# Rotary queries of two heads in one tile, in a two-layer attention, pooling and convolution kernel

**Trace summary.** One profiled execution on the slowest core, in us unless ns is written; L12 is line 12 of the kernel. 1 busy time (PEld: TensorE's weight loads), 2 busy tenths in 40 slices (PEclk: granted clock), 3 DMA queues, 4 the chain that ended last, 5 costly groups with the idle time before them and its releaser, 6 DMA issues.

```text
span 482.6 us, 9280 instructions; the slowest of 8 cores (478.1 to 482.6 us)
## 1 busy us (share of the span) xinstructions
PE 445.2 (92%) x3004; PEld 238.7 (49%) x3004; DVE 315.7 (65%) x515; ACT 254.0 (53%) x393; POOL 101.0 (21%) x198
## 2 busy tenths in 40 slices
PE   1779979999999899999999899999998999999991
PEld 0224545545443456565554345644443566665680
DVE  2359118857575988897436718657575999895476
ACT  3500067431427877886337966131337888885351
POOL 0630020611517122223400000000424122221000
PEclk9989979999999999999999999999999999999996
DMA  6999999997459999999799544234059999998036
GB/s 166 246 171 171 168 182 174 160 191 121 68 88 133 184 193 197 179 188 191 99 155 170 113 88 87 50 103 89 0 91 150 172 185 182 187 179 149 1 131 219
DMA packets 118943, 69.66 MB, mean 144 GB/s; under 512 B 104412, under 2 KB 107100, under 8 KB 117232
## 3 DMA queue, kind: packets, MB, share of 16 engines
q0 software_dynamic: 11760, 32.29, 42.3%
q1 hardware_dynamic: 107136, 36.77, 38.4%
HBM read 69.35 MB, written 6.82 MB: 158 GB/s over the span
## 4 chain that ended last, share of the span: by engine, by line
PE 67%; DMA 16%; DVE 4%; SPq 4%; issue 3%; ACT 2%; POOL 2%; DVEq 0%; ACTq 0%; POOLq 0%
PE psS L470 17%; DMA ring<-w_in 12%; PE psO L614 7%; PE psS L627 7%; PE psS L588 6%; PE psS L593 6%; PE psO L470 5%; PE psS L547 3%; SPq L1522 3%; DMA work<-work 2%; DMA xT_s<-xT 2%; PE psS L500 2%; PE psS L539 2%; PE psS L326 1%; DVE xT_s L1209 1%
## 5 line engine op out<-in xcount | busy, mean ns | idle before, releaser
L1165 DVE TENSOR_SCALAR_CACHE_REDUCE work<-psS 128x1536 f32<-128x1536 f32 x64 | 111.9, 1755 | 18.7 <-PE psS L593 8.4
L470 PE MATMUL psS<-hT,ring 128*128 128x512 bf16 x432 | 102.2, 385 | 1.6 <-DMA ring<-w_in 1.6
L833 ACT ACTIVATE work<-work,lowest 128x1536 bf16<-128x1536 f32 x52 | 81.4, 1568 | 5.4 <-DVE work L1165 5.0
L588 PE MATMUL psS<-knT,qnT 128*128 128x512 bf16 x192 | 72.8, 379 | 4.0 <-ACT hT L823 1.9
L593 PE MATMUL psS<-krall,qrT 68*128 68x512 bf16 x192 | 73.0, 380 | 0.0
L470 PEld LDWEIGHTS psS<-hT,ring 128*128 128x128 bf16 x432 | 41.6, 99 | 51.5 <-issue 5.5
L614 PE MATMUL psO<-work,hT 128*128 128x256 bf16 x384 | 47.1, 273 | 1.4 <-DMA work<-work 1.2
L614 PEld LDWEIGHTS psO<-work,hT 128*128 128x128 bf16 x384 | 37.0, 97 | 14.3 <-issue 4.4
L627 PE MATMUL psS<-mixT,ring 128*128 128x512 bf16 x176 | 39.6, 380 | 0.1
L1408 POOL TENSOR_TENSOR work<-work,mixT 128x256 f32<-128x256 f32 x32 | 21.5, 671 | 78.7 <-ACT work L840 78.7
L790 ACT ACTIVATE mixT<-psS,bias 128x512 bf16<-128x512 f32 x13 | 8.5, 689 | 49.0 <-DVE bias L928 39.4
(11 more groups left out here) (204 smaller groups left out, 696.1 us busy)
## 6 DMA issues: line engine op xcount, KB each, us to landing
ring<-w_in POOLq DMA_DIRECT2D x9, 1024.0 KB, 16.5
xT_s<-xT SPq DMA_DIRECT2D x8, 512.0 KB, 10.3
ring<-w_out POOLq DMA_DIRECT2D x4, 1024.0 KB, 9.8
work<-w_mod POOLq DMA_DIRECT2D x13, 256.0 KB, 10.3
mslot<-w_mod POOLq DMA_DIRECT2D x13, 256.0 KB, 14.3
ring<-w_in POOLq DMA_DIRECT2D x4, 512.0 KB, 11.0
ckvT_out<-work SPq DMA_DIRECT2D x4, 512.0 KB, 5.1
ring<-w_mod POOLq DMA_DIRECT2D x8, 256.0 KB, 11.6
```

Of the source, the lines that this page charges most:

```text
L470: ins = e.matmul(psG[b], slot[:, k * w + off:k * w + off + 128], hT[:, k, hsl(half)], start=(k == 0), stop=(k == 7))
L588: e.matmul(psG[b], qnT[h][:, t * 128:(t + 1) * 128], knT[h][:, c * 512:(c + 1) * 512], start=True, stop=False)
L833: e.activation(out=prob[u % 5], in_=ssb[u % 2], func=AF.Exp, scale=-1.0, bias=lowest[:, u % 4:u % 4 + 1], accum_out=sums[:, u % 4:u % 4 + ...
L1165: e.tensor_scalar(out=ssb[u % 2], in0=psS[u % 2][:, :], scalar1=1.0, scalar2=None, op0=ALU.mult, op1=ALU.min, accum_out=lowest[:, u % 4:u ...
```

**Old kernel.**

| what | value |
|---|---|
| time, median of 3 runs | 486.22 us (485.52 to 487.28) |
| the profiled execution: its time, its span on the slowest core | 484.19 us, 482.6 us |
| spans of the eight cores | 478.1 to 482.6 us |
| mean granted TensorE clock of the cores | 0.977 to 0.986 |
| busy TensorE, VectorE, ScalarE, GpSimd | 92%, 65%, 53%, 21% |
| the chain that ended last: TensorE, DMA, VectorE | 67%, 16%, 4% |

**Task.**

```python
def apply_rope(x, cos, sin):
    x32 = x.astype(jnp.float32)
    x1, x2 = x32[..., :AXIS_DIM], x32[..., AXIS_DIM:]          # AXIS_DIM = 32
    return jnp.concatenate([x1 * cos - x2 * sin, x2 * cos + x1 * sin], axis=-1).astype(x.dtype)

h = rmsnorm(x, g_norm) * (1.0 + scale[:, None]) + shift[:, None]
cq, ckv_raw, kr, g_mla, px, g_pool, cb, cc, ch, g_conv = jnp.split(h @ w_in, offs, axis=-1)
q = (rmsnorm(cq, g_q) @ w_uq).reshape(B, L, MLA_HEADS, QK_DIM)  # 4 heads, 128 + 64
q_nope, q_rope = q[..., :NOPE_DIM], q[..., NOPE_DIM:]
q_rope = apply_rope(q_rope, cos[:, None], sin[:, None])
kr = apply_rope(kr, cos, sin)
kv = (rmsnorm(ckv_raw, g_kv) with the cached latents @ w_ukv)
attn = mla_attention(q_nope, q_rope, k_nope, kr_all, v)
y = x + gate[:, None] * (concatenate([silu(g_mla) * attn, silu(g_pool) * pool, silu(g_conv) * conv]) @ w_out)
```

**Change tried.** One `qr` tile now holds the rotary queries of two heads: first halves of both, then second halves of both, 32 partitions each. Columns of `w_uq` that were there twice are gone (1,024 columns to 768), and `qr` tiles fall from 8 to 4 a layer. VectorE multiplies the whole tile by the cosine (128 partitions), and twice reads 64 partitions of PSUM crosswise for the product with the sine; then it makes two sums of 32 partitions for each head. The key's tile goes the same way, its halves stored twice: three products and two sums in place of two and one. The table `cs` has cosine and sine on all 128 partitions, twice its size, in one load. A separate buffer takes one of the later pieces of `w_mod` that lay in `wq`, and the waits for the last `qr` name the new last tile and the last `qn`.

```diff
@@ -97,7 +97,11 @@
...
         h, half = i // 4, i // 2 % 2
-        prep.append(("qn" if i % 2 == 0 else "qr", h, half))
+        if i % 2 == 0:
+            prep.append(("qn", h, half))
+        elif h % 2 == 0:
+            prep.append(("qr", h // 2, half))
         if i % 2 == 1:
@@ -218,10 +222,10 @@
...
     din("xT", (D, T)); din("cvec", (128, 8)); din("ctx_ckvT", (DEPTH, 256, 512)); din("ctx_krT", (DEPTH, 64, 512))
-    din("maskq", (4, T)); din("maskk", (4, NKEY)); din("cs", (128, T)); din("poolA", (128, 2176))
+    din("maskq", (4, T)); din("maskk", (4, NKEY)); din("cs", (128, 2, T)); din("poolA", (128, 2176))
     din("convfix", (128, 1)); din("ident", (128, 128))
     din("w_mod", (DEPTH, 24, 128, 1024)); din("b_modT", (128, DEPTH, 24)); din("g_normT", (128, DEPTH, 8))
-    din("w_in", (DEPTH, 128, 8 * IN_W)); din("g_qT", (128, DEPTH, 3)); din("w_uq", (DEPTH, 128, 3072))
+    din("w_in", (DEPTH, 128, 8 * IN_W)); din("g_qT", (128, DEPTH, 3)); din("w_uq", (DEPTH, 128, 2304))
     din("g_kvT", (128, DEPTH, 2)); din("w_ukv", (DEPTH, 128, 2048)); din("pool_w", (DEPTH, 4, 64, 64))
@@ -243,10 +247,11 @@
...
         pwpad = [sb("pwpad%d" % i, (128, 4, 128), BF) for i in range(DEPTH)]
-        cs = sb("cs_s", (128, T), F32)
-        wq = sb("wq", (128, 3, 1024), BF)
+        cs = sb("cs_s", (128, 2, T), F32)
+        wq = sb("wq", (128, 3, 768), BF)
         wkv = sb("wkv", (128, 2, 1024), BF)
         mslot = [sb("mslot%d" % i, (128, 1024), BF) for i in range(3)]
+        mextra = sb("mextra", (128, 1024), BF)
         ones = sb("ones", (128, 128), BF)
@@ -280,7 +285,7 @@
...
         rs = [work[:, W_RS + i * 1024:W_RS + (i + 1) * 1024] for i in range(2)]
-        ropeA, ropeB = work[0:64, W_ROPE:W_ROPE + 512], work[0:64, W_ROPE + 512:W_ROPE + 1024]
+        ropeA, ropeB = work[:, W_ROPE:W_ROPE + 512], work[:, W_ROPE + 512:W_ROPE + 1024]
@@ -295,7 +300,8 @@
...
         mlate = [t[:, :] for t in mslot] + [work[:, i * 512:(i + 1) * 512].bitcast(BF) for i in range(5)]
-        mramp = [[wq[:, i, 0:1024] for i in range(3)] +
+        wqflat = wq[:, :, :].rearrange("p k n -> p (k n)")
+        mramp = [[wqflat[:, 0:1024], wqflat[:, 1024:2048], mextra[:, :]] +
                  [ring[win_slot(l, 5)][:, i * 1024:(i + 1) * 1024] for i in range(4)] for l in range(DEPTH)]
@@ -828,7 +834,7 @@
...
                                ("rec", l, (u - 4) // 2) if u > 3 else ("rec", l - 1, 15) if l else None,
-                               ("pool", l, 1, 3), ("qr", l, 3, 1), ("st", l, 0)):
+                               ("pool", l, 1, 3), ("qr", l, 1, 1), ("qn", l, 3, 1), ("st", l, 0)):
                     e.wait_ge(s, v)
@@ -960,25 +966,29 @@
...
-            def rope(tile, half, out, made, shift=None):
+            def rope(tile, half, outs, shift=None):
...
                     e.wait_ge(s, v)
-                roped.append(made)
-                for out1, rows, name in ((ropeA, slice(0, 64), "a"), (ropeB, slice(64, 128), "b")):
-                    free = [("free", tile)] if name == "b" else []
+                roped.append(outs[-1][2])
+                for out1, rows, i, part in ((ropeA, slice(0, 128), 0, "a"), (ropeB[0:64, :], slice(64, 128), 1, "b"),
+                                            (ropeB[64:128, :], slice(0, 64), 1, "c")):
+                    made = [("rope part", tile, part)] + ([("free", tile)] if part == "c" else [])
                     if shift is None:
-                        e.tensor_tensor(out=out1, in0=ps[rows, :], in1=cs[rows, hsl(half)],
-                                        op=ALU.mult).then_inc(sig("d_rope", made + (name,), *free), 1)
+                        e.tensor_tensor(out=out1, in0=ps[rows, :], in1=cs[rows, i, hsl(half)],
+                                        op=ALU.mult).then_inc(sig("d_rope", *made), 1)
                     else:
-                        e.scalar_tensor_tensor(out=out1, in0=ps[rows, :], scalar=shift[rows, :], in1=cs[rows, hsl(half)],
-                                               op0=ALU.add, op1=ALU.mult).then_inc(
-                            sig("d_rope", made + (name,), *free), 1)
-                for s, v in at("dve", made + ("b",)):
-                    e.wait_ge(s, v)
-                e.tensor_tensor(out=out, in0=ropeA, in1=ropeB, op=ALU.add).then_inc(sig("d_rope", made), 1)
+                        e.scalar_tensor_tensor(out=out1, in0=ps[rows, :], scalar=shift[rows, :], in1=cs[rows, i, hsl(half)],
+                                               op0=ALU.add, op1=ALU.mult).then_inc(sig("d_rope", *made), 1)
+                for s, v in at("dve", ("rope part", tile, "c")):
+                    e.wait_ge(s, v)
+                for out, r, made in outs:
+                    for low, r1 in ((0, r), (32, 64 + r)):
+                        e.tensor_tensor(out=out[low:low + 32, :], in0=ropeA[r1:r1 + 32, :], in1=ropeB[r1:r1 + 32, :],
+                                        op=ALU.add).then_inc(sig("d_rope", made), 1)
@@ -986,7 +996,7 @@
...
                 i = BIAS["kr", 0]
-                rope(tile, half, krT[:, hsl(half)], ("kr out", l, half), None if l else bias[:, i:i + 1])
+                rope(tile, half, [(krT[:, hsl(half)], 0, ("kr out", l, half))], None if l else bias[:, i:i + 1])
                 for s, v in at("dve", ("kr out", l, half), ("S", l - 1, NU - 1) if l else None):
@@ -1110,10 +1120,11 @@
...
                 else:
-                    _, h, half = tile
+                    _, pair, half = tile
                     for s, v in at("dve", ("S", l - 1, NU - 1) if l else None):
                         e.wait_ge(s, v)
-                    rope(name, half, qrT[h][0:64, hsl(half)], ("qr out", l, h, half))
+                    rope(name, half, [(qrT[h][0:64, hsl(half)], 32 * (h % 2), ("qr out", l, h, half))
+                                      for h in (2 * pair, 2 * pair + 1)])
@@ -1312,7 +1323,7 @@
...
-                for s, v in at("pool", ("qr", l, 3, 1), ("win used", l, 5)):
+                for s, v in at("pool", ("qr", l, 1, 1), ("qn", l, 3, 1), ("win used", l, 5)):
                     e.wait_ge(s, v)
@@ -1502,7 +1513,7 @@
...
                 e.wait_ge(s, v)
-            e.dma_start(out=cs[:, :], in_=dr["cs"][:, :]).then_inc(sig("cs", "cs", by=16), 16)
+            e.dma_start(out=cs[:, :, :], in_=dr["cs"][:, :, :]).then_inc(sig("cs", "cs", by=16), 16)
             for l in range(DEPTH):
@@ -1580,11 +1591,11 @@
...
         cos, sin = np.cos(ang).astype(np.float32), np.sin(ang).astype(np.float32)
-    cs = np.zeros((128, L), np.float32)
-    cs[0:32] = cos.T
-    cs[32:64] = cos.T
-    cs[64:96] = -sin.T
-    cs[96:128] = sin.T
+    cs = np.zeros((128, 2, L), np.float32)
+    for r in range(0, 128, 32):
+        cs[r:r + 32, 0] = cos.T
+        cs[r:r + 32, 1] = sin.T if r < 64 else -sin.T
     return cs
@@ -1592,17 +1603,18 @@
     cut = lambda a, n: list(range(a, a + n))
-    cols = cut(0, 640) + cut(704, 384) + cut(640, 64) + cut(672, 32) + cut(640, 32) + cut(1088, 384) + cut(2496, 256)
+    cols = cut(0, 640) + cut(704, 384) + 2 * cut(640, 32) + 2 * cut(672, 32) + cut(1088, 384) + cut(2496, 256)
     cols += cut(1984, 128) + cut(2240, 128) + cut(1728, 128) + cut(1472, 256)
...
     cols = [h * 192 + i for h in range(4) for i in range(128)]
-    for h in range(4):
-        r = h * 192 + 128
-        cols += list(range(r, r + 64)) + list(range(r + 32, r + 64)) + list(range(r, r + 32))
+    for h in (0, 2):
+        for r in (h * 192 + 128, h * 192 + 320, h * 192 + 160, h * 192 + 352):
+            cols += list(range(r, r + 32))
     return cols
```

**Effect.** Change in run time: +1.4%.

The kernel became slower: 492.92 us median of 4 runs (492.57 to 493.70), against 486.56 us for the kernel before, a ratio of 1.0143 (95% interval 1.0112 to 1.0175). The profiled execution took 493.12 us, with spans of 487.7 to 491.5 us.

A forecast was written before the change was run, and what follows sets the result against it. TensorE, busy without a gap, was taken to bound both stretches where the rotary queries are made. From 486.2 us, 5.2 saved and 1.0 of waiting added gave 482.0 us, between 479.5 and 485.5.

The forecast's parts named there:

- TensorE is spared 5.2 us: Rotary query stretches, both layers: four query tiles fewer in each, at 0.65 us a tile, take 5.2 us off TensorE.
- VectorE's added work was given 1 us: Layer 0, behind key and norms: pooling inputs read up to 2.8 us later, delaying a bank; 1 us of waiting allowed.
- Its count: Rotary work per layer: query operations from 24 to 28, the two key tiles' from 6 to 10; 5.6 us more altogether.
- the price of a sum: VectorE's rotary sums: each estimated at 0.70 us, like a product over 512 columns, whatever its partitions.
- VectorE at some 80% of the stretch: Query stretches: VectorE works about 41 us of 51.4 and 37 of 48.4, still below TensorE.
- The rival: the doubled table lands late: Key's first product, at 72.17 us: table lands only at 81.1, time near 488 us; held unlikely, slower overall 0.10.

**Why the prediction was wrong.**

**The main cause: which PSUM bank a far tile gets.** The forecast was 482.0 us, and 492.92 was measured. The prediction took the change to act only in the stretch where the queries are made. But the four tiles that each layer loses also counted in the rotation of PSUM banks, and the output tiles behind attention draw from that rotation. The first of them moved from bank 1 in both layers to banks 3 and 5, which hold the last scores. TensorE then waited 2.0 us in each layer for VectorE to read them. Behind ten of the sixteen waits (eight cores, two layers) its granted clock also fell from 1.00 to 0.50 (from 2.4 to 1.2 GHz) for part of the next microseconds. Together that cost 3.7 to 7.1 us by core. With one line that moves the rotation on by the four missing places at the end of each layer's stage the changed kernel went from 1.0143 to 0.9984 of the time before; with the same line, which there moves it to the wrong banks, the old kernel went to 1.0101. By these two runs the phase costs 5 to 8 us. It is the cause of the slowdown, and no term of the prediction's sum had it.

**TensorE is spared 5.2 us.** This was right. A tile still takes 0.81 us from the first matmul to the end of the third, and the stage of layer 1 became 2.2 us shorter of 2.6 expected. With VectorE's rotary work cut, and tile order and banks as before, the kernel took 0.9877 of the time before, or 6 us less, and each layer's stage was 2.6 us shorter in the median of the cores: the gain is there when nothing else takes it.

**VectorE's added work was given 1 us.** Its count was right (16 instructions more, 531 after 515) and so was the price of a sum (0.70 us on 32 partitions as on 64). The step from there failed: VectorE at some 80% of the stretch was taken to be hidden. In the trace VectorE takes its work in order: a `qn` tile whose matmuls were over at 97.56 us was read only at 99.94, behind the lump of rotary work that began at 94.86. The Trainium skill says the same of its queue (strictly first in, first out: "TensorE: Matmul & The Clock Gate", section "Architectural detail: the array is 16× 32×32, not 1× 128×128"). So a lump of 4.95 us stands in front of every read behind it, and a tile's bank is not free before its read. In layer 0 on core 4 TensorE waited 1.9 us behind the key and the norms and 1.5 us behind the convolution, which GpSimd has to gate before ScalarE's next read may start; the 2.6 us of this stage went there. The lumps and the convolution can be seen in the timeline of VectorE and GpSimd, before and then after:

```profile
116.22 0.74 DVE L1075 TENSOR_SCALAR work<-work,conv_wT_s 128x1024 f32<-128x1024 f32 x1
...
119.39 1.41 DVE L973 TENSOR_TENSOR work<-psS,cs_s 64x512 f32<-64x512 f32 x2 [0.56 <-PE psS L547]
...
124.06 2.35 POOL L1415 TENSOR_TENSOR work<-work 128x1024 f32<-128x1024 f32 x1 [1.86 <-DVE work L1087]
```

```profile
122.33 0.75 DVE L1085 TENSOR_SCALAR work<-work,conv_wT_s 128x1024 f32<-128x1024 f32 x1
...
126.25 2.12 DVE L981 TENSOR_TENSOR work<-psS,cs_s 128x512 f32<-128x512 f32 x3
...
128.48 2.82 DVE L990 TENSOR_TENSOR qrT<-work 32x512 bf16<-32x512 f32 x4
...
132.09 2.34 POOL L1426 TENSOR_TENSOR work<-work 128x1024 f32<-128x1024 f32 x1 [8.89 <-DVE work L1097]
```

The convolution began 6 us later and GpSimd's gate 8 us later, although TensorE had less to do. Moving the tiles back to their old order, with the old banks, did not help (0.9993); cutting the work in that order did (0.9877). So VectorE's added work costs up to 0.0116 x 486.5 = 5.6 us, not 1; the run with less work went below the amount of the kernel before (26 operations a layer, where that has 30), so this bounds the cost from above. How much of it hangs on the place of the lumps is not settled: in the old order a lump met GpSimd's gate, and one of its sums took 2.50 us, not 0.68, just ahead of a read for which TensorE waited 2.3 us. Nor were the key's lumps and the queries' cut one without the other. With the 5 to 8 us of the rotation, and less the 1 us allowed, this is about the 10.9 us by which the forecast was off (an estimate from these runs).

**The rival: the doubled table lands late.** It did not come about. The load took 11.6 to 12.9 us over the cores, not 22.6. It came close: on four of the eight cores, core 4 among them, the key's first product waited for it last. But on core 4 that product started at 71.63 us, not later than the 72.17 of before.

**What stays open.** The scores of layer 0 took 3.9 us longer on core 4, because TensorE waited 4.5 us for the first transposes. Asking for the second output weight as late as in the changed kernel, in the old one, left its time at 1.0015 and lengthened the transposes only from 8.1-9.0 to 8.5-10.3 us, while the changed kernel has 10.7-12.3. With VectorE's rotary work cut, and the old order and banks, they took 8.4-9.0 us and the scores 66.7 us in the median of the cores (66.4 before), so VectorE's work or the tile order is behind it; the way from there to the transposes is not shown. A piece of `w_mod` that also came later (136.7 us after 128.9) was not tried.

**What to carry to other kernels.**

Where tiles take buffers in rotation, a tile that is removed moves the buffer of every tile behind it: count the rotation before and after a change, and look up who holds the buffer of the first tile behind the next stage. A change of order can also bring operations of two engines together that did not meet before. A stretch in which one engine is busy without a gap gives back what that engine is spared only if the readers behind it keep up tile by tile; longer operations in single file on the reader are paid at the first tile that needs their bank or their result, long before the reader's busy share is full. When a change of 1% is lost, put back the rotation first: here it was one line.

**What was not expected of the hardware.**

A wait of TensorE of 2.0 us cost 1.7 to 2.1 us or 3.3 to 3.6 us, as its granted clock stayed at 1.00 or fell to 0.50 behind it: on core 4 in layer 1 it fell, and the next eight matmuls took 2.77 us, not 1.89. A VectorE sum of two tiles in SBUF (the on-chip memory) took 2.50 us, not 0.68, while GpSimd's product of 2.33 us ran; why is not shown. Doubling the table's bytes from 512 to 1,024 KB, with as many rows twice as long, lengthened its load from 11.3 only to 12.9 us on core 4 (from 10.8-11.9 to 11.6-12.9 over the cores), among other loads.
